# Final norm of the first stack taken together with the next block's norm, from one residual

### What is the reference?

```
def _rms(x, gain):
    y = x * rsqrt(mean(x * x) + 1e-6)
    return y * gain

# end of the first stack
x = x + 0.5 * swiglu_ffn(rms_norm(x, ffn2_norm[1]), ffn2_w_in[1], ffn2_w_out[1])
x = rms_norm(x, final_norm)
# beginning of the second stack
x = x + 0.5 * _swiglu(_rms(x, norm_gain[0, 0]), ffn_w_in[0, 0], ffn_w_out[0, 0])
h = _rms(x, norm_gain[0, 1])
x = x + _hgrn2(h, ...)
```

### What does the change do?

FinalNorm is gone. Write x for the residual after ffn3, g for final_norm, h for ffn4's gain. The old kernel made y = x g / s with s the root of mean(x x) + eps, then normed y again. Since s is one number per token, the second norm of y equals x g h divided by the root of mean((x g)(x g)) + eps (mean(x x) + eps). So both norms can be taken from x:

- Hh and Hl for ffn4 are made in ffn3's out-stage from X with the product of both gains (both_gains), in the usual place;
- besides SQ there is FSQ, the square of x times g, and its sum FSUM; at the end DVE adds eps times SQSUM to FSUM, and the square root gets eps squared as its bias;
- PE sums FSUM and SQSUM (norm_twice), ACT takes two roots, STD and FSTD;
- X itself, which ffn4's out-stage adds to, is scaled by g / s later, at the end of ffn4's in-stage on DVE (dve_final_norm);
- the new tiles lie in room of the arena that was free in these blocks, so that no address of another tile moves.

```diff
-UNSPLIT = ("final_norm", "mix_norm0")
+UNSPLIT = ("mix_norm0",)
...
+        self.both_gains = self.at("both_gains", 90 * KB, [P, 2 * NC])
+        self.FSQ = self.at("FSQ", 86 * KB, [P, 2, T])
+        self.FSUM = self.at("FSUM", 88 * KB, [P, T])
+        self.FSTD = self.at("FSTD", 89 * KB, [P, T])
...
     def prep(self, eng, e, src, gain, c, split=True, square=True, wait=None):
...
-        k = self.k
+        k, twice = self.k, gain == "final_norm"
         ns, nq = self.split_n[e] + c, self.square_n[e] + c
+        scale = k.both_gains[:, c:c + 1] if twice else k.v1(gain, c)
         if e == "act":
...
             if split:
-                eng.activation(k.Hh[:, c, :], src[:, c, :], ACT.Copy, scale=k.v1(gain, c)).then_inc(k.h_hi, 1)
+                if twice:
+                    eng.wait_ge(k.both_ready, 2)
+                eng.activation(k.Hh[:, c, :], src[:, c, :], ACT.Copy, scale=scale).then_inc(k.h_hi, 1)
...
+            if twice:
+                if c >= 2:
+                    eng.wait_ge(k.fsq_added, c - 1)
+                eng.activation(k.FSQ[:, c % 2, :], src[:, c, :], ACT.Square, scale=k.v1(gain, c)).then_inc(k.fsq_ready, 1)
         else:
...
+            if twice:
+                eng.wait_ge(k.fsq_ready, c + 1)
+                if c == 0:
+                    ins = eng.tensor_copy(k.FSUM[:], k.FSQ[:, 0, :])
+                else:
+                    eng.wait_ge(k.fsq_added, c)
+                    ins = eng.tensor_tensor(k.FSUM[:], k.FSUM[:], k.FSQ[:, c % 2, :], ALU.add)
+                ins.then_inc(k.fsq_added, 1)
+                if c == NC - 1:
+                    eng.wait_ge(k.fsq_added, NC)
+                    eng.wait_ge(k.sq_added, nq + 1)
+                    eng.scalar_tensor_tensor(k.FSUM[:], k.SQSUM[:], EPS, k.FSUM[:], ALU.mult, ALU.add).then_inc(k.fsum_ready, 1)
...
+    def norm_twice(self, eng, e, then=None):
...
+            eng.wait_ge(k.fsum_ready, 1)
+            eng.matmul(k.bank[4][:, :T], k.ones, k.FSUM[:], start=True, stop=True)
+            eng.matmul(k.bank[4][:, T:], k.ones, k.SQSUM[:], start=True, stop=True).then_inc(k.ss_ready, 1)
...
+            eng.activation(k.STD[:], k.bank[4][:, :T], ACT.Sqrt, bias=k.both_gains[:, NC:NC + 1], scale=1.0 / D).then_inc(k.std_ready, 1)
+            eng.activation(k.FSTD[:], k.bank[4][:, T:], ACT.Sqrt, bias=k.col(C_EPS), scale=1.0 / D).then_inc(k.fstd_ready, 1)
+            eng.preload_act_table(then)
...
+    def dve_final_norm(self, dve):
...
+        dve.wait_ge(k.fstd_ready, 1)
+        dve.reciprocal(k.FSTD[:], k.FSTD[:]).then_inc(k.frstd_ready, 1)
+        dve.wait_ge(k.frstd_ready, 1)
+        for c in range(NC):
+            dve.scalar_tensor_tensor(k.X[:, c, :], k.X[:, c, :], k.v1("final_norm", c), k.FSTD[:],
+                                     ALU.mult, ALU.mult).then_inc(k.x_scaled, 1)
+        dve.wait_ge(k.x_scaled, NC)
...
+        if self.next_gain == "final_norm":
+            g0, g1 = (k.vec[:, COL[n]:COL[n] + NC] for n in ("final_norm", GAIN_OF["ffn4"]))
+            dve.memset(k.both_gains[:, NC:NC + 1], EPS * EPS).then_inc(k.both_ready, 1)
+            dve.tensor_tensor(k.both_gains[:, :NC], g0, g1, ALU.mult).then_inc(k.both_ready, 1)
...
+        if self.normed_twice:
+            sh.dve_final_norm(dve)
         sh.dve_resid(dve, self.st_out, 0.5, self.next_gain, self.keys_next)
...
-class FinalNorm:
...
-        self.sh.pe_keep_awake(pe, 13, self.k.ones)
```

More of the change, by code:

```diff
@@ L529, in pe_stage, with pe_first_stage @@
                 body(i)
-    def pe_first_stage(self, pe, st, pair=False):
+    def pe_first_stage(self, pe, st, pair=False, norm=None):
         self.split_n["pe"] += NC
-        self.pe_stage_h(pe, st, lambda: self.norm(pe, "pe"), pair=pair)
+        self.pe_stage_h(pe, st, lambda: (norm or self.norm)(pe, "pe"), pair=pair)
     def pe_entry_stage(self, pe, st):
@@ L584, in prep @@
                 eng.wait_ge(k.h_hi, ns + 1)
-                eng.scalar_tensor_tensor(k.Hl[:, c, :], src[:, c, :], k.v1(gain, c),
+                eng.scalar_tensor_tensor(k.Hl[:, c, :], src[:, c, :], scale,
                                          k.Hh[:, c, :].bitcast(F32), ALU.mult, ALU.subtract).then_inc(k.h_lo, 1)
@@ L672, in norm @@
         self.norm_n[e] += 1
+    def norm_twice(self, eng, e, then=None):
+        k, n = self.k, self.norm_n[e]
+        if e == "pe":
+            self.square_n["pe"] += NC
+            eng.wait_ge(k.sq_added, self.square_n["pe"])
+            eng.wait_ge(k.fsum_ready, 1)
+            eng.matmul(k.bank[4][:, :T], k.ones, k.FSUM[:], start=True, stop=True)
+            eng.matmul(k.bank[4][:, T:], k.ones, k.SQSUM[:], start=True, stop=True).then_inc(k.ss_ready, 1)
+        elif e == "act":
+            eng.wait_ge(k.ss_ready, n + 1)
+            eng.wait_ge(k.rstd_ready, n)
+            eng.activation(k.STD[:], k.bank[4][:, :T], ACT.Sqrt, bias=k.both_gains[:, NC:NC + 1], scale=1.0 / D).then_inc(k.std_ready, 1)
+            eng.activation(k.FSTD[:], k.bank[4][:, T:], ACT.Sqrt, bias=k.col(C_EPS), scale=1.0 / D).then_inc(k.fstd_ready, 1)
+            eng.preload_act_table(then)
+        else:
+            eng.wait_ge(k.std_ready, n + 1)
+            eng.reciprocal(k.R[:], k.STD[:]).then_inc(k.rstd_ready, 1)
+        self.norm_n[e] += 1
+    def dve_final_norm(self, dve):
+        k = self.k
+        dve.wait_ge(k.fstd_ready, 1)
[5 more added lines that the diff above has]
+        dve.wait_ge(k.x_scaled, NC)
     def norm_exp(self, eng, e):
@@ L685, with __init__ @@
 class FeedForward:
-    def __init__(self, sh, name, order, nxt, keys_next=False, keys_now=False):
+    def __init__(self, sh, name, order, nxt, keys_next=False, keys_now=False, normed_twice=False):
         self.sh, self.k, self.n, self.next_gain = sh, sh.k, order, nxt
+        self.norm = sh.norm_twice if normed_twice else sh.norm
+        self.normed_twice = normed_twice
         self.keys_next, self.keys_now = keys_next, keys_now
@@ L699, in pe @@
         else:
-            sh.pe_first_stage(pe, self.st_in)
+            sh.pe_first_stage(pe, self.st_in, norm=self.norm)
         done = 2 + FC * self.n
@@ L707, in act @@
         sh, k, st = self.sh, self.k, self.st_in
-        sh.norm(act, "act", ACT.Silu)
+        self.norm(act, "act", ACT.Silu)
         if self.keys_now:
@@ L734, in dve @@
         sh, k, st = self.sh, self.k, self.st_in
-        sh.norm(dve, "dve")
+        if self.next_gain == "final_norm":
+            g0, g1 = (k.vec[:, COL[n]:COL[n] + NC] for n in ("final_norm", GAIN_OF["ffn4"]))
+            dve.memset(k.both_gains[:, NC:NC + 1], EPS * EPS).then_inc(k.both_ready, 1)
+            dve.tensor_tensor(k.both_gains[:, :NC], g0, g1, ALU.mult).then_inc(k.both_ready, 1)
+        self.norm(dve, "dve")
         dve.wait_ge(k.rstd_ready, sh.norm_n["dve"])
@@ L3036, in make_blocks @@
         gain = "final_norm" if nxt == "final" else GAIN_OF.get(nxt)
+        if b == "final":
+            continue
         if b.startswith("ffn"):
-            out.append(FeedForward(sh, b, n_ffn, gain, keys_next=b == "ffn5", keys_now=b == "ffn6"))
+            out.append(FeedForward(sh, b, n_ffn, gain, keys_next=b == "ffn5", keys_now=b == "ffn6",
+                                   normed_twice=n > 0 and flow[n - 1] == "final"))
             n_ffn += 1
@@ L3042, in make_blocks @@
     return out
-MIXERS = {"rwkv": Rwkv7, "xattn": CrossAttention, "gmlp": GatedMlp, "final": FinalNorm, "hgrn": Hgrn2, "dil": Dilated}
+MIXERS = {"rwkv": Rwkv7, "xattn": CrossAttention, "gmlp": GatedMlp, "hgrn": Hgrn2, "dil": Dilated}
 def program(nc, io, blocks, counts):
```

3 lines of the change are left out of this document (added).

### What does the profiler show before the change?

One profiled execution on the slowest core, in us unless ns is written; L12 is line 12 of the kernel. 1 busy time (PEld: TensorE's weight loads), 2 busy tenths in 40 slices (PEclk: granted clock), 3 DMA queues, 4 the chain that ended last, 5 costly groups with the idle time before them and its releaser, 6 DMA issues.

```text
span 2571.5 us, 60615 instructions
## 1 busy us (share of the span) xinstructions
PE 2499.3 (97%) x23347; PEld 2432.0 (95%) x23347; DVE 1745.9 (68%) x2868; ACT 1317.2 (51%) x1997; POOL 79.1 (3%) x122
## 2 busy tenths in 40 slices
PE   8998999999999999999999999899999999999999
PEld 8997877989999999989999999899999999999999
DVE  6757686667757667766756757967666566666774
ACT  5534544455545455555545547465455455555552
POOL 0000452000000000000000000000000000000000
PEclk9999999999999999999999999999999999999999
DMA  5663201535655664545654655245655565553564
GB/s 202 217 216 117 100 11 44 169 127 180 213 176 191 210 214 157 164 140 186 211 165 159 213 167 197 67 132 196 208 169 194 196 179 154 163 157 107 193 210 137
DMA packets 119825, 424.89 MB, mean 165 GB/s; under 512 B 16673, under 2 KB 24564, under 8 KB 119412
## 3 DMA queue, kind: packets, MB, share of 16 engines
q1 hardware_dynamic: 111616, 411.65, 48.4%
q10 hardware_dynamic: 8052, 11.04, 2.3%
HBM read 421.51 MB, written 1.12 MB: 164 GB/s over the span
## 4 chain that ended last, share of the span: by engine, by line
PE 85%; DVE 5%; ACT 2%; issue 2%; POOL 1%; DMA 0%; ACTq 0%; DVEq 0%; POOLq 0%
PE bank L478 19%; PE bank L472 19%; PE bank L477 19%; PE bank L398 5%; PE bank L400 4%; PE bank L399 4%; PE bank L2359 1%; ACT hi L341 1%; DVE lo L349 1%; PE bank L453 1%; PE bank L1761 1%; PE bank L454 1%; PE bank L455 1%; PE bank L1734 1%; PE bank L1280 1%
## 5 line engine op out<-in xcount | busy, mean ns | idle before, releaser
L349 DVE TENSOR_TENSOR lo<-raw,hi 128x1024 fp32r<-128x1024 f32 (+1 forms) x728 | 934.9, 1292 | 382.1 <-ACT hi L341 380.1
L341 ACT ACTIVATE hi<-raw 128x1024 fp32r<-128x1024 f32 (+1 forms) x728 | 782.7, 1106 | 302.8 <-PE bank L400 167.1
L472 PE MATMUL bank<-Hh,hi 128*128 128x256 f32 x3024 | 837.9, 277 | 3.3 <-DVE lo L349 2.0
L478 PE MATMUL bank<-Hh,lo 128*128 128x256 f32 x3024 | 838.5, 277 | 0.0
L477 PE MATMUL bank<-Hl,hi 128*128 128x256 f32 x3011 | 833.7, 277 | 0.0
L472 PEld LDWEIGHTS bank<-Hh,hi 128*128 128x128 f32 x3024 | 567.8, 188 | 4.5 <-DVE lo L349 4.3
L478 PEld LDWEIGHTS bank<-Hh,lo 128*128 128x128 f32 x3024 | 569.4, 188 | 0.0
L477 PEld LDWEIGHTS bank<-Hl,hi 128*128 128x128 f32 x3011 | 565.7, 188 | 0.0
L472 PE MATMUL bank<-Ah,hi 128*128 128x256 f32 x1408 | 389.8, 277 | 2.7 <-DVE lo L349 1.6
L478 PE MATMUL bank<-Ah,lo 128*128 128x256 f32 x1408 | 390.3, 277 | 0.0
L477 PE MATMUL bank<-Al,hi 128*128 128x256 f32 x1400 | 387.4, 277 | 0.0
(11 more groups left out here) (428 smaller groups left out, 4036.9 us busy)
## 6 DMA issues: line engine op xcount, KB each, us to landing
raw<-in_w SPq DMA_DIRECT2D x600, 512.0 KB, 3.4
raw<-in_w SPq DMA_DIRECT2D x128, 704.0 KB, 4.6
dB<-dil_bias ACTq DMA_DIRECT2D x16, 384.0 KB, 10.5
X<-in_x SPq DMA_DIRECT2D x2, 512.0 KB, 5.6
mem_x<-in_mem ACTq DMA_DIRECT2D x2, 512.0 KB, 3.3
gWS<-in_ws ACTq DMA_DIRECT2D x1, 1024.0 KB
gBS<-in_bs ACTq DMA_DIRECT2D x1, 1024.0 KB
out_x<-X SPq DMA_DIRECT2D x4, 256.0 KB, 2.6
```

Of the source, the lines that this page charges most:

```text
L341: act.activation(k.hi[:, q, :w], k.raw[:, q, :w], ACT.Copy).then_inc(k.hi_ready, 1)
L349: dve.tensor_tensor(k.lo[:, q, :w], k.raw[:, q, :w], k.hi[:, q, :w].bitcast(F32), ALU.subtract).then_inc(k.lo_ready, 1)
L472: pe.matmul(out, wh, xh, start=first, stop=False)
L478: mm = pe.matmul(out, wl, xh, start=False, stop=last)
```

### How long did it take before?

| | us |
|---|---|
| three timed runs | 2571.77, 2577.43, 2579.57 |
| their median | 2577.43 |
| the profiled execution | 2573.3 |
| span of its records | 2571.5 |

### Did it help?

| | before | after |
|---|---|---|
| median of seven timed runs, us | 2575.71 | 2563.81 |
| lowest and highest | 2570.78, 2579.57 | 2556.56, 2565.94 |
| the profiled execution, its span | 2573.3, 2571.5 | 2564.82, 2563.0 |

What follows compares the result with a forecast made beforehand. TensorE (PE), 85% of the chain that ended last, was taken to bound the kernel. Terms -12.88 + 0.43 + 0.1 = -12.35 us took the timed median 2577.43 to 2565.1 us (-0.48%), range 2557 to 2573.

Steps and rivals of the forecast that it cites:

- The serial chain: Between ffn3 and ffn4, the final norm's wait on DVE and ACT goes: 133.42 us becomes 120.54, -12.88 us.
- the joint: Last product of ffn_out3 to first of ffn_out4: 133.42 us before the change, from which the saving was measured.
- the model: Same stretch from ffn1 to ffn2, without a final norm between, 120.54 us; the change was to give ffn3 to ffn4 this form.
- The second sum: At ffn4's norm, PE sums both FSUM and SQSUM; one more sum, covered by nothing, costs +0.43 us.
- Squares, sums and the combination hidden: In ffn_out3, 0.45 us more ACT work per chunk is hidden; last chunk's sums ready 1.4 us before PE: no cost.
- The root FSTD at no cost: On ACT between STD and the table load: 0.47 us, taken from the first silu's 1.26 us wait; no cost.
- The moved final norm: End of ffn_in4 on DVE: 5.08 us, X 2.97 us late, 0.15 us spare at ffn_out4's fifth slab; +0.1 us.
- The DRAIN you can't avoid: Rule read as holding DVE after each moved final-norm operation, 3.2 us in all, sum -9.2; chance 0.02.
- A slow ffn4: Rival: the second norm sum tips PE into 3.7% slower steps from ffn_in4's fifth slab, +6.3 us, 2571.4; chance 0.16.
- The late DVE: Rival: at ffn_out4's fifth slab PE idles up to 3.2 us, 2568.2; chance 0.05, late sums included.
- the slow rhythm lasting to ffn5: Rival: slow PE steps from ffn4 through hgrn and ffn5, 458 us of them, cost 17 us: 2582; chance 0.04.
- ffn6, called a loser or winner of a draw: Rival: ffn6, slow in the first profile, falls into the fast rhythm instead: -18.7 us, 2558.7; chance 0.03.

Runs made afterwards that it cites:

- onesum: The changed kernel without the SQSUM sum on PE, both roots taken from FSUM's sum: joint 120.54 us, profiled execution 2559.9 us.
- awake18: The kernel before with 18 instead of 13 unread PE products in FinalNorm: joint 133.35 us, profiled execution 2568.5 us.
- fsq3: The changed kernel with two further unread squares on ACT in every chunk of ffn_out3: joint 125.33 us, profiled execution 2564.6 us.
- early: The changed kernel with the final norm of X ahead of ffn_in4's first gate, not at its end: joint 131.79 us, profiled execution 2577.8 us.
- best: spread, plus ffn6's copy of R and last low half of the keys moved behind the second iteration's gates: median 2557.48 us, ratio 0.9931 to the kernel before.
- last9: The changed kernel with eight further unread squares on ACT in the last chunk alone: joint 123.46 us, profiled execution 2560.4 us.
- tailrec: The changed kernel with a second, unread reciprocal behind the eight scalings at the end of ffn_in4: profiled execution 2565.8 us.
- before_again: The kernel before, unchanged, profiled a second time: joint 133.71 us, profiled execution 2574.1 us.
- spread: The changed kernel with the final norm of X dealt out over five iterations of ffn_in4: median 2561.24 us, ratio 0.9949 to the kernel before.

### Why was the prediction right, and where it wasn't?

*The serial chain, -12.88.* Right in size, as the joint is now the model's to the hundredth once the second sum is taken off (onesum). Its explanation was partly wrong. The prediction put what exceeds the 10.57 us without useful products down to products at the lower clock. awake18 had the clock at 1.00 and the joint at 133.35: the surplus of some 2 us is the first chunks coming one by one from DVE, 0.73 us each. The change removes that as well, so the term held.

*The second sum, +0.43.* Measured 0.42 to 0.43.

*Squares, sums and the combination hidden.* Right: ffn_out3 keeps its length and FSUM is there 1.79 us ahead of PE (predicted 1.4). But the tightest cover in the last chunk was not the one named. ACT's table load ends 0.67 us ahead of the root, and fsq3, which used this up, paid 4.37.

*The root FSTD at no cost.* Right: of the 1.26 us ahead of the first silu 0.90 are left.

*The moved final norm, +0.1 with bounds 0 and 0.3.* Its timing was right: 5.47 us from the start of Al to the start of X, predicted 5.42, and the low half met PE within 0.05 us of its asking. The nine steps took 5.13 us at their new place, 1470.35 to 1475.48, against 5.08, and 5.36 in early. The page "VectorE: DVE Perf Modes" of the Trainium skill, section "The DRAIN you can't avoid", as the prediction reads it, would have them 3.2 us longer; the section adds that a next operation that is not held starts earlier, which the prediction left out, and the operations here overlap. **The price of being late is the mis-sized term**: it measured +1.99, +1.99 and +0.12 in three traces (and +0.08 in onesum, which has the same tail). I had weighed a slow rhythm as a rival, but begun by the second norm sum, and had costed this late slab by its wait alone; both are one event. With 1.99 the sum is -10.5, with 0.12 -12.3.

*The rivals.* A slow ffn4 did not come in the in-stage, only in the out-stage, at 2 of the 6.3 us. fsq3 shows it in the in-stage: 4.37 us, where the prediction's 3.7% of 108.9 us are 4.0. The late DVE and the slow rhythm lasting to ffn5 did not come: the next norm ended it. ffn6, called a loser or winner of a draw, is one: 8 of 12 traces slow.

So the time was met because the large terms were read whole from a joint of the same trace; against a lost 2 us in two traces of three stand other stretches, which scatter by more. That it was met to 1.3 us is luck: the three medians of the kernel after lie 5.6 us apart (2558.20 to 2563.81).

### What carries over to other kernels?

When a block is to be fused away, look for a place in the same trace where the same two neighbours meet without it, and take the whole stretch to a common landmark as the price; a sum of idle gaps would have missed 2 of 12.9 us here. Work taken off the bound engine's path must land where its new engine has room: the same nine operations cost 0, 0.1 to 2, or 11 us, by where they stood in ffn_in4. Where a step arrives "just in time", its price is what the bound engine does after being late, not the wait.

### What did the runs show of the hardware that was not expected?

At a granted clock of 1.00 PE holds one of two steps, 113.3 or 117.8 ns per product, for whole stages. A fifth slab that comes a few hundredths of a microsecond late can tip it, and the same program goes either way. I call it late where the step at its first or second product is above 0.13 us. In ffn1 to ffn7 of the thirteen traces 28 stages have one: ffn_in6 in the twelve traces other than best; ffn_out4 in six, the three of after, onesum, last9 and tailrec; ffn_in4 in fsq3, last9 and early; and seven more, ffn_in3 in onesum and fsq3, ffn_in4 in the first trace of the kernel before, ffn_in5 in before_again and awake18, ffn_in7 in spread and early. Behind 15 of them PE was slow, behind 13 fast. How late doesn't decide it: slow after 0.03, 0.05, 1.35 and 5.0 us, fast after 0.04, 0.12 and 0.87. In the 154 stages without a late fifth slab no slow rhythm began at this place.

Two other places change the rhythm. At the norm sum it turned over in all 91 in-stages: 84 times from 113.3 to 117.8 (one is in the earlier trace rows), 7 times from 117.8 to 113.3. Behind the split product of the fourth slab it was 113.3 in all 91; in the out-stages the split product ended nine of twelve slow rhythms. The seven in-stages that ran fast from the norm on, and so came to their fifth slab 39 steps of 4.5 ns, 0.18 us, earlier, are just the seven late ones named last: so a slow stretch ahead of a norm sum can make the next fifth slab late. What in PE or in its weight loads makes the two rhythms, and why a norm sum turns them over, stays open.
